# A hybrid decoder trunk: a mixer's projection, turns and head norms in another order

### What does this kernel compute?

```python
def hybrid_mixer(h, cos, sin, w_in, sinks, conv_w, head_norm_w, w_out):
    proj = h @ w_in                                   # 1024 x 2304: q, k, v, B, C, H
    q, k, v = ...                                     # rope on q and k
    attn = sliding_window_attention(q, k, v, sinks)   # 8 heads of 64
    gate_b, gate_c, hc = ...                          # 512 columns each
    conv = gate_b * causal_depthwise_conv(gate_c * hc, conv_w)
    y = jnp.concatenate([attn, conv], axis=-1).reshape(B, S, N_MIX_HEADS, HEAD_DIM)
    y = rms_norm(y, head_norm_w.reshape(N_MIX_HEADS, HEAD_DIM)).reshape(B, S, MIX_WIDTH)
    return y @ w_out
```

### What does the change do?

Unit 8 now holds the B columns and units 6 and 7 the H columns. On TensorE the B product stands behind the values, in bank 0; the turn of the attention rows comes next, then the sum of the taps; the turns of the first probabilities and of the convolution's rows stand between the two row tiles of a unit. The squares of the attention heads are one ScalarE activation for each row tile with a sum by heads on VectorE. For the roots VectorE forms mean plus epsilon, GpSimd raises 16 elements on each partition to the power -0.5, and VectorE waits for it. The casts of some units are issued earlier or later.

```diff
--- before.py
+++ after.py
@@ -158,7 +158,7 @@
         ssq_h = sb("ssq_h", [P, T, NH])
         var_h = sb("var_h", [P, T, NH])
         rstd_h = sb("rstd_h", [P, T, NH])
-        newton = sb("newton", [P, T, NH])
+        half_neg_h = sb("half_neg_h", [P, T, N_Q])
         smax = sb("smax", [P, T, N_Q])
         m_sb = sb("m_sb", [P, T, N_Q])
         neg_m = sb("neg_m", [P, T, N_Q])
@@ -202,7 +202,7 @@
         s_ang, s_trig = sem("angles_ready"), sem("sin_cos_ready")
 
         s_ssq, s_rstd, s_xn = sem("squares_summed"), sem("rstd_ready"), sem("rows_normed")
-        s_hsq = sem("head_squares_ready")
+        s_hsq, s_hvar, s_hrstd = sem("head_squares_ready"), sem("head_variances_ready"), sem("head_rstd_ready")
         s_turn, s_thi, s_tlo = sem("rows_turned"), sem("xT_hi_written"), sem("xT_lo_written")
 
         s_pjo, s_last, s_rope = sem("proj_copied"), sem("last_chunk_copied"), sem("rope_done")
@@ -235,9 +235,9 @@
 
         CHUNK = [(0, CH), (CH, CH), (C0, CH), (H0, CH)]
         B2_AT, B2_WIDTH = 2 * CH, C0 - 2 * CH
-        B2_UNIT = 6
-        CHUNK_UNIT = ((0, 2), (1, 3), (4, 5), (7, 8))
-        CHUNK_BANK = ((0, 1), (2, 3), (0, 1), (3, 2))
+        B2_UNIT = 8
+        CHUNK_UNIT = ((0, 2), (1, 3), (4, 5), (6, 7))
+        CHUNK_BANK = ((0, 1), (2, 3), (0, 1), (2, 3))
         OUT_ORDER = ((0, 0), (1, 0), (0, 1), (1, 1))
 
         def turn_bank(j, b):
@@ -312,14 +312,11 @@
         def _(sp):
             def mixer(l):
                 src = w_in[l].rearrange("(k p) n -> p k n", p=P)
-                for c, h in ((0, 0), (1, 0), (0, 1), (1, 1), (2, 0), (2, 1)):
+                for c, h in ((0, 0), (1, 0), (0, 1), (1, 1), (2, 0), (2, 1), (3, 0), (3, 1)):
                     if l or c or h:
                         load_unit(sp, (MIX[l] + CHUNK_UNIT[c][h], 0),
                                   src[:, 4 * h:4 * h + 4, CHUNK[c][0]:CHUNK[c][0] + CH])
                 load_unit(sp, (MIX[l] + B2_UNIT, 0), src[:, :, B2_AT:B2_AT + B2_WIDTH])
-                for h in range(2):
-                    load_unit(sp, (MIX[l] + CHUNK_UNIT[3][h], 0),
-                              src[:, 4 * h:4 * h + 4, CHUNK[3][0]:CHUNK[3][0] + CH])
                 src = w_out[l].rearrange("(k p) n -> p k n", p=P)
                 for i, (n, h) in enumerate(OUT_ORDER):
                     load_unit(sp, (MIX[l] + IN_UNITS + i, 0), src[:, 4 * h:4 * h + 4, n * CH:(n + 1) * CH])
@@ -413,6 +410,7 @@
                 last = pool.memset(freq[:, i:i + 1], float(inv_freq[i]))
             last.then_inc(s_const, 1)
             pool.memset(half_neg[:], -0.5)
+            pool.memset(half_neg_h[:], -0.5)
 
             link(pool.memset(ident_b[:], 0.0))
             pool.affine_select(ident_b[:], ident_b[:], [[-1, P]], ALU.not_equal, 1.0, base=0, channel_multiplier=1)
@@ -447,6 +445,10 @@
                 pool.dma_start(conv_row[:], conv_w[l].unsqueeze(0).partition_broadcast(P)).then_inc(s_conv, 16)
                 if l == 0:
                     pool.dma_start(w_row[:], ffn_norm_w[L - 1:L, :].partition_broadcast(P)).then_inc(s_wrow, 16)
+                for i, heads in enumerate((slice(0, N_Q), slice(N_Q, NH))):
+                    pool.wait_ge(s_hvar, 2 * l + i + 1)
+                    pool.tensor_tensor(rstd_h[:, :, heads], var_h[:, :, heads], half_neg_h[:], ALU.pow
+                                       ).then_inc(s_hrstd, 1)
                 rsqrt(2 * l + 1)
 
             pool.wait_ge(s_wrow, 16)
@@ -544,7 +546,7 @@
                     else:
                         act.copy(pT_own[:, :, g - 4, :], ps[:, g - 4, :]).then_inc(s_pTA, 1)
 
-                ahead(base + 4)
+                ahead(base + 5)
                 act.wait_ge(s_rstd, 2 * l + 1)
                 copy_out(0)
                 if l == 0:
@@ -558,9 +560,10 @@
                 act.wait_ge(s_qkT, l + 1)
                 act.mul(qT[:, 0:2, :], ps[:, 4, :], HEAD ** -0.5).then_inc(s_qkA, 1)
                 act.copy(kT[:], ps[:, 6, :]).then_inc(s_qkA, 1)
+                ahead(base + 8)
                 copy_out(2)
+                act.activation(table[:], half_neg[:], ACT.Exp)
                 ahead(base + 9)
-                act.activation(table[:], half_neg[:], ACT.Exp)
                 act.wait_ge(s_negm, T * l + 1)
                 exps(1)
                 act.wait_ge(s_negm, T * l + 2)
@@ -571,18 +574,16 @@
                 probs_out(2)
                 copy_out(3)
                 probs_out(4)
-                ahead(base + 12)
+                ahead(base + 11)
 
                 for i, t in enumerate((1, 0)):
                     act.wait_ge(s_o, T * l + i + 1)
-                    for h in range(N_Q):
-                        cols = slice(h * HEAD, (h + 1) * HEAD)
-                        last = act.activation(squared[:, t, cols], ps[:, 4 + t, cols], ACT.Square,
-                                              accum_out=ssq_h[:, t, h:h + 1])
-                    last.then_inc(s_hsq, 1)
+                    act.activation(squared[:, t, 0:AW], ps[:, 4 + t, :], ACT.Square).then_inc(s_hsq, 1)
                 turn_hi(3 * l + 1, range(2))
+                ahead(base + 12)
                 act.wait_ge(s_gated, l + 1)
                 act.activation(squared[:, :, AW:D], xn[:, :, AW:D], ACT.Square).then_inc(s_hsq, 1)
+                ahead(base + 13)
                 turn_hi(3 * l + 1, range(2, 4))
                 ahead(base + MIX_UNITS + 1)
                 squares(2 * l + 1, 0, 8 * l)
@@ -847,16 +848,11 @@
                     xs = x_sb[:, t, n * CH:(n + 1) * CH]
                     dve.tensor_tensor(xs, ps[:, bank + stride * t, :], xs, ALU.add).then_inc(s_added, 1)
 
-            def head_rsqrt(heads):
-
-                v, r, n = var_h[:, :, heads], rstd_h[:, :, heads], newton[:, :, heads]
-                link(dve.tensor_scalar(v, ssq_h[:, :, heads], 1.0 / HEAD, EPS, ALU.mult, ALU.add))
-                link(dve.tensor_scalar(r.bitcast(I32), v.bitcast(I32), -0.5, float(0x5f3759df), ALU.mult, ALU.add))
-                for _ in range(3):
-
-                    link(dve.tensor_tensor(n, r, r, ALU.mult))
-                    link(dve.scalar_tensor_tensor(n, n, -0.5, v, ALU.mult, ALU.mult))
-                    link(dve.scalar_tensor_tensor(r, n, 1.5, r, ALU.add, ALU.mult))
+            def head_rsqrt(i, heads):
+
+                dve.tensor_scalar(var_h[:, :, heads], ssq_h[:, :, heads], 1.0 / HEAD, EPS, ALU.mult,
+                                  ALU.add).then_inc(s_hvar, 1)
+                dve.wait_ge(s_hrstd, i + 1)
 
             def by_head(dst, src, scale):
                 src, dst = (a.rearrange("p t (h d) -> p t h d", d=HEAD) for a in (src, dst))
@@ -898,19 +894,14 @@
                     link(dve.tensor_scalar(neg_m[:, t, :], m_sb[:, t, :], -1.0, None, ALU.mult))
                     dve.tensor_tensor(sink_d[:, t, :], sinks[:, l, :], neg_m[:, t, :], ALU.add).then_inc(s_negm, 1)
                 ahead(base + 9)
-                dve.wait_ge(s_used, base + B2_UNIT + 1)
-                for t in range(T):
-                    last = dve.tensor_scalar(proj[:, t, B2_AT:B2_AT + B2_WIDTH],
-                                             ps[:, 2, t * B2_WIDTH:(t + 1) * B2_WIDTH], rstd[:, t:t + 1], None,
-                                             ALU.mult)
-                last.then_inc(s_last, 1)
-                ahead(base + 10)
                 dve.wait_ge(s_exp, 6 * (l + 1))
                 dve.wait_ge(s_esink, l + 1)
                 link(dve.tensor_tensor(den[:], row_sum[:], sink_e[:], ALU.add))
                 link(dve.reciprocal(rden[:], den[:]))
                 link(dve.tensor_tensor(den[:], rden[:], rden[:], ALU.mult))
                 for g in (1, 3, 5):
+                    if g == 5:
+                        ahead(base + 10)
                     dve.wait_ge(s_pT, 6 * l + g + 1)
                     if g < 4:
                         dve.tensor_copy(pT_two[:, 2 * (g % 2):2 * (g % 2) + 2, g // 2, :],
@@ -925,23 +916,32 @@
                 for i, v in ((2, hc), (1, taps[0]), (0, taps[1])):
                     dve.tensor_tensor(v, u, conv_row[:, i, :].unsqueeze(1).to_broadcast([P, T, CW]),
                                       ALU.mult).then_inc(s_tap, 1)
-                ahead(base + 11)
 
                 attn, conv = slice(0, N_Q), slice(N_Q, NH)
-                dve.wait_ge(s_hsq, 3 * l + 2)
+                for i, t in enumerate((1, 0)):
+                    dve.wait_ge(s_hsq, 3 * l + i + 1)
+                    last = dve.tensor_reduce(ssq_h[:, t, attn], squared[:, t, 0:AW].rearrange(
+                        "p (h d) -> p h d", d=HEAD), AX, ALU.add)
+                link(last)
                 link(dve.tensor_tensor(ssq_h[:, :, attn], ssq_h[:, :, attn], den[:], ALU.mult))
-                head_rsqrt(attn)
+                head_rsqrt(2 * l, attn)
                 link(dve.tensor_tensor(rden[:], rden[:], rstd_h[:, :, attn], ALU.mult))
                 by_head(xn[:, :, 0:AW], ps[:, 4:4 + T, :], rden[:]).then_inc(s_xn, 1)
```

(30 more changed lines are left out.)

### What did one profiled run look like?

The page is one execution under the profiler, slowest core; times in us unless marked ns, Lnnn a source line. Parts: engine busy times, 40 slices in busy tenths (PEclk is TensorE's granted clock), DMA queues, the critical chain, the costliest instruction groups (busy, mean ns, idle before and its releaser), DMA issues.

```text
span 1466.7 us, 18690 instructions
## 1 busy us (share of the span) xinstructions
PE 1420.4 (97%) x6602; PEld 1172.0 (80%) x6604; DVE 1141.7 (78%) x863; ACT 940.9 (64%) x837; POOL 26.4 (2%) x74
## 2 busy tenths in 40 slices
PE   6999999999997999999999999999999999999996
PEld 5768888888875788888888888888888888888885
DVE  4666545445575888998898898899889889889986
ACT  4635344444454677777777777777777777777774
POOL 2001000001001000000000000000000000000000
PEclk9999999999998999999999999999999999999999
DMA  9425555554532799999999999999999999999992
GB/s 338 158 86 172 201 185 187 192 180 161 188 107 85 247 388 379 363 349 382 342 349 377 376 355 369 383 333 360 367 371 345 386 350 349 373 377 367 354 378 96
DMA packets 184838, 429.17 MB, mean 293 GB/s; under 512 B 8096, under 2 KB 10192, under 8 KB 184784
## 3 DMA queue, kind: packets, MB, share of 16 engines
q1 hardware_dynamic: 182736, 425.77, 80.6%
q0 software_dynamic: 576, 2.62, 0.5%
q10 hardware_dynamic: 1472, 0.04, 0.1%
HBM read 427.36 MB, written 1.05 MB: 292 GB/s over the span
## 4 chain that ended last, share of the span: by engine, by line
PE 96%; DVE 2%; ACT 1%; issue 1%; DMA 0%; ACTq 0%; SPq 0%; DVEq 0%; POOL 0%; POOLq 0%
PE ps L1208 30%; PE ps L1210 29%; PE ps L1209 29%; PE ps L1404 2%; PE ps L1301 1%; DVE xT_lo L821 1%; PE ps L1228 1%; PE ps L1524 0%; PE ps L1525 0%; PE ps L1497 0%; PE ps L1498 0%; PE ps L1411 0%; PE ps L1279 0%; PE ps L1290 0%; ACT xT_hi L492 0%
## 5 line engine op out<-in xcount | busy, mean ns | idle before, releaser
L275 DVE TENSOR_TENSOR lo<-raw,hi 128x2048 fp32r<-128x2048 f32 x404 | 919.9, 2289 | 249.2 <-ACT hi L270 248.8
L270 ACT CAST hi<-raw 128x2048 fp32r<-128x2048 f32 x404 | 773.5, 1917 | 301.8 <-PE ps L1210 299.4
L1208 PE MATMUL ps<-hi,xT_hi 128*128 128x512 f32 (+1 forms) x896 | 354.0, 395 | 15.1 <-DVE xT_lo L821 12.9
L1210 PE MATMUL ps<-hi,xT_lo 128*128 128x512 f32 (+1 forms) x896 | 348.9, 389 | 0.0
L1209 PE MATMUL ps<-lo,xT_hi 128*128 128x512 f32 (+1 forms) x896 | 348.5, 389 | 0.0
L1208 PE MATMUL ps<-hi,hT_hi 128*128 128x512 f32 x544 | 211.9, 389 | 1.9 <-DVE hT_lo L1094 1.9
L1209 PE MATMUL ps<-lo,hT_hi 128*128 128x512 f32 x544 | 211.7, 389 | 0.0
L1210 PE MATMUL ps<-hi,hT_lo 128*128 128x512 f32 x544 | 211.6, 389 | 0.0
L1208 PEld LDWEIGHTS ps<-hi,xT_hi 128*128 128x128 f32 x896 | 170.3, 190 | 51.2 <-issue 17.3
L1210 PEld LDWEIGHTS ps<-hi,xT_lo 128*128 128x128 f32 x896 | 170.1, 190 | 35.2
L1209 PEld LDWEIGHTS ps<-lo,xT_hi 128*128 128x128 f32 x896 | 170.5, 190 | 32.9
(11 more groups left out here) (220 smaller groups left out, 743.2 us busy)
## 6 DMA issues: line engine op xcount, KB each, us to landing
raw<-in_moe_w_gate SPq DMA_DIRECT2D x112, 1024.0 KB, 6.4
raw<-in_moe_w_up SPq DMA_DIRECT2D x112, 1024.0 KB, 6.8
raw<-in_moe_w_down SPq DMA_DIRECT2D x112, 1024.0 KB, 5.7
raw<-in_w_in SPq DMA_DIRECT2D x18, 1024.0 KB, 5.4
raw<-in_dense_w_gate SPq DMA_DIRECT2D x14, 1024.0 KB, 5.1
raw<-in_dense_w_up SPq DMA_DIRECT2D x14, 1024.0 KB, 5.0
raw<-in_dense_w_down SPq DMA_DIRECT2D x14, 1024.0 KB, 4.7
raw<-in_w_out SPq DMA_DIRECT2D x8, 1024.0 KB, 5.0
```

Source lines behind the costliest of these rows:

```text
L270: act.copy(hi[s % SPLIT][:], raw[s % RAW][:]).then_inc(s_hi, 1)
L275: dve.tensor_tensor(lo[s % SPLIT][:], raw[s % RAW][:], hi[s % SPLIT][:].bitcast(F32), ALU.subtract).then_inc(s_lo, 1)
L1208: pe.matmul(out_ap, a_hi, b_hi, start=start, stop=False, **kw)
L1210: return pe.matmul(out_ap, a_lo, b_hi, start=False, stop=stop, **kw)
```

### How fast was the old version?

| what | value |
|---|---|
| median of three runs (lowest to highest) | 1469.09 us (1467.38 to 1469.27) |
| the profiled execution's own time | 1468.45 us |
| its span | 1466.7 us |
| TensorE busy | 1420.4 us (97%) |
| VectorE busy, ScalarE busy, GpSimd busy | 1141.7, 940.9, 26.4 us |
| TensorE's share of the chain that ended last | 96% |
| layer 0: product of the last B columns starts; H columns' first matmul starts | 59.99; 65.84 us |
| layer 0: values start | 79.58 us |
| layer 0: mean ns of one L926 multiply of the taps on VectorE | 1217 |
| granted clock of TensorE, 96.5 to 100 us; 436 to 441 us; 445 to 457 us | 0.51; 0.81; 0.86 |

### What did the forecast say?

TensorE, 97% busy and 96% of the chain, was taken to bound the mixer. Turn waits of 9.1 us plus clock made 12.5 us saved, less 3 us given back: 9.5 us, so 1459.5 us, range 1455 to 1470 us.

### Did it help?

New time over old: 0.9897, so faster.

| what | before | after |
|---|---|---|
| median of four runs each, us (lowest to highest) | 1468.71 (1467.38 to 1469.27) | 1453.84 (1451.64 to 1454.19) |
| ratio, 95% interval | | 0.9897 (0.9880 to 0.9914) |
| the profiled execution's own time; its span, us | 1468.45; 1466.7 | 1451.64; 1449.9 |
| TensorE busy, us | 1420.4 | 1414.3 |
| granted clock of TensorE, mean | 0.990 | 0.994 |

What follows compares the result with a forecast made beforehand.

Steps and rivals of the forecast that it cites:

- The turn waits: TensorE's four waits in the mixers, about 2.28 us each, for VectorE's low part of turned rows: 9.1 us gone.
- The clock behind those waits: TensorE's half-speed clock after the waits for turned rows, layers 0 and 1, should mostly go: 3 to 5 us more.
- the count of the idle time that the change could win: TensorE's winnable idle time in the mixers, taken as four waits for turned rows, 9.1 us; its work only moved.
- The power on GpSimd: Between squares and turns: sixteen elements take 1 to 2 us, the slow first call costs about 2 us; 3 us given back.
- the room in front of the first turn: Layer 0: B product until 85.1 us, VectorE done near 82.0 plus 1.5 us; turn waits only if power exceeds 1.5 us.
- the room that was forecast: Ahead of the second turn, about 3 us of room for the power on GpSimd.
- The strongest way to the other side: GpSimd power costs by element, always starts slowly: 6.5 us, 17 us of waits, 1473.5 us; slower by over 0.2%: 0.13.

### Why the prediction missed its range

The main cause of the gain is that TensorE no longer stands still behind the turns of the mixer (the transposes of the rows ahead of w_out). The turn of the attention rows now runs ahead of the sum of the convolution's taps, and the turn of the convolution's rows inside a unit of w_out, so that both evictions (the writing of the turned rows' high and low parts by ScalarE and VectorE) are covered: four waits of 2.28 us, 9.1 us, are gone, and with them 5.1 us of half clock. The kernel before with only the second turn moved inside a unit took 1462.24 us against 1468.11. The first turn can stand so early only because the B product, 5.9 us, was moved in front of it: with that turn alone moved, TensorE waited 6.6 us for the rows in each layer and the kernel took 1481.60 us. With the whole change but this turn behind the tap sum it took 1466.99 us, and the gain is gone; but part of that loss is a wait of 3.9 and 2.3 us ahead of the second turn, as the changed kernel has two splits of weights ahead of the convolution's gating, which only the early turn hides.

The forecast was 9.5 us less, 1459.5 us, with 1455 us as its low end; measured were 14.9 us less, 1453.84 us. Point by point:

- The turn waits, 9.1 us saved: right in mechanism and size. The second turn alone, moved inside a unit of the kernel before, gave 5.9 us, two waits of 2.28 us and some clock.
- The clock behind those waits, "3 to 5 us", of which the sum took 3.4: 5.1 us in the profiles, three stretches of 1.7 us at 90, 430 and 450 us. Such stretches come and go between executions, so this term is not sure to a microsecond or two.
- The step that failed is the count of the idle time that the change could win: it held the four waits for turned rows and nothing else. The diff also moves one cast of weights, that of unit 4, ahead of the first copy of the projection, and the prediction priced no cast. Before, TensorE waited 2.0 us for the low part of that unit at 41.5 us, and a fourth stretch of half clock, 1.7 us, followed. That wait was put down to "issue", not to VectorE. The early cast alone gave 4.0 us (1464.15 us against 1468.11, interval 0.3 to 5.3 us); taking it back from the changed kernel cost 3.7 us, of which the trace shows the wait, 2.0 us, and no half clock behind it.
- That term alone, added to 9.5 us, makes 13.2 to 13.5 us, which is still just inside the stated range. It took two smaller errors on the same side as well: the next term, 1.8 us, and the clock, 1.7 us above what the sum took.
- The power on GpSimd, "1 to 2 us, and the first call about 2 us more, 3 us given back", was mis-sized: it took 2.90 to 2.94 us in every call, with no slow first one, and gave back only 1.2 us, 0.6 us in each layer. Its price was set too low, and the room in front of the first turn too small: variances were ready 1.9 us behind the values' end (77.5 against 75.6 us), where 2.8 us (82.0 against 79.2 us) had been assumed. The two errors cancelled in part. The second turn had the room that was forecast, about 3 us, and used nearly all of it: its rows were ready at 98.16 us and it began at 98.31 us.
- The strongest way to the other side, a power that costs by the element and takes 6.5 us in each call, with 17 us of waits, did not occur: at 2.9 us it took less than half of that.
- By rows the bill is 9.1 + 2.1 + 6.8 - 1.2 = 16.8 us, the difference of the two profiled spans; the medians differ by 14.9 us. Where the 2 us between the profiled execution of after and its median went is open, as only the fastest one has a trace. A likely place is the experts' part: from the second mixer's row norm to the end it took 1000.4 to 1000.7 us in four of the profiles (before and after among them) and 1002.0 to 1002.6 us in the four others, with the same instructions. Differences of up to 2 us between single executions should be read with that in mind.

Moving the roots to GpSimd is no part of the gain. With the roots back on VectorE the kernel took 1450.43 us, 0.9883 of the kernel before where the changed one took 0.9897, and TensorE's waits ahead of the attention turns were gone. The Trainium skill, GPSIMD Engine Reference, section 4.1 Engine selection, recommends VectorE over GpSimd for elementwise add, multiply and max on a tile. A power is another operation; for these 16 elements on each partition VectorE came out ahead here too, even with ten instructions instead of one (2.31 us from the variance to the next product, 3.23 us by way of GpSimd).

The Trainium skill, PSUM — Partial Sum Buffer, section Engine vs sequencer instructions, says that matmuls start and complete in program order. The trace agrees: where the turn stood ahead of the tap sum and its rows were 6.6 us late, the tap sum, whose operands were there, waited as well.

### What carries over to other kernels?

TensorE worked through its instructions in program order, so the eviction behind a transpose is covered by independent work that follows the transpose, and the transpose can move up only if as much work stands in front of it as its input takes; count both sides. The place of a transpose also decides what the evicting engine does under the next product: with the turn put back late, two splits of weights slid out from under the tap sum, and the waits that this gave, 3.9 and 2.3 us, were no shorter than the 2.28 us of the eviction itself. Read every wait of the stage that a diff touches, also one put down to "issue", and ask of each moved line which of them it ends: by the medians one line of casts was worth a quarter of the whole gain. And do not read the loss from taking one step back as that step's worth: other steps may have been fitted to it.

### What did the runs show of the hardware?

- A power with exponent -0.5 on GpSimd took 2.90 to 2.94 us for 128x16 elements in all four calls of the changed kernel. For 128x2 it took 0.70 to 0.71 us at the start of the program and behind the second mixer, but 2.84 us behind the first mixer and ahead of the second, where the addition just before it took 1.40 us instead of 0.19 us. That was so in the kernels before and after (2.83 to 2.86 us before); why these two places are slow was not settled. The idle time ahead does not decide it: 19.17 us of it came before a slow call and 19.22 us before a fast one.
- The first products of the program run at about half the pace (0.63 us each instead of 0.39 us) for a length that differs between executions, while the granted clock of that stretch reads 1.00: the second turn of layer 0 began at 22.08, 22.59, 23.07 and 23.61 us in four profiles whose instructions up to there are nearly the same.
- TensorE's granted clock fell to half behind some waits of 2.0 to 2.3 us and not behind others: before, the wait at 95.12 us was followed by a fall and that at 111.05 us by none; with the early cast alone neither of the two waits of layer 0 was. Each such fall cost 1.7 us. Behind the waits of 0.6 us none was seen.
